# Hyena filters, their norms and two spectra placed in the second expert layer

**Trace summary.** One profiled execution on the slowest core, in us unless ns is written; L12 is line 12 of the kernel. 1 busy time (PEld: TensorE's weight loads), 2 busy tenths in 40 slices (PEclk: granted clock), 3 DMA queues, 4 the chain that ended last, 5 costly groups with the idle time before them and its releaser, 6 DMA issues.

```text
span 1732.5 us, 24690 instructions
## 1 busy us (share of the span) xinstructions
PE 1667.0 (96%) x9909; PEld 1025.9 (59%) x9909; DVE 757.6 (44%) x1488; ACT 334.7 (19%) x755; POOL 45.7 (3%) x86
## 2 busy tenths in 40 slices
PE   7999999999999999999999999999999999999998
PEld 3876644554444447888956445544444487778884
DVE  1658432222221215996773222221222457746864
ACT  1111400100000003561232001000000234321221
POOL 0100000000000000010000000000000000000000
PEclk9999999999999999999999999999999999999999
DMA  9978799999999998896358999999999886224421
GB/s 400 373 276 350 323 425 424 424 424 424 425 424 425 425 425 323 304 371 261 143 218 355 422 424 424 424 425 424 424 425 415 367 329 232 119 97 146 146 80 50
DMA packets 82091, 576.85 MB, mean 333 GB/s; under 512 B 9132, under 2 KB 11436, under 8 KB 12848
## 3 DMA queue, kind: packets, MB, share of 16 engines
q1 hardware_dynamic: 70992, 494.74, 69.4%
q0 software_dynamic: 10976, 80.43, 11.9%
HBM read 574.08 MB, written 1.06 MB: 332 GB/s over the span
## 4 chain that ended last, share of the span: by engine, by line
PE 65%; DMA 15%; SPq 12%; DVE 3%; ACT 2%; issue 2%; DVEq 0%; ACTq 0%
PE ps L340 62%; SPq L1638 10%; DMA slab<-in_moe_gu 9%; DMA cst<-in_moe_gu 3%; DMA wbuf<-in_moe_gu 2%; PE ps L344 2%; DMA wbuf<-in_ev_in 1%; ACT slab L347 1%; SPq L1660 1%; DVE hma L567 1%; PE ps L465 0%; SPq L1652 0%; DVE gds L788 0%; DMA wbuf<-in_ada 0%; SPq L633 0%
## 5 line engine op out<-in xcount | busy, mean ns | idle before, releaser
L340 PE MATMUL ps<-slab 128*128 128x128 f32 (+4 forms) x3672 | 564.1, 343 | 12.2 <-DMA slab<-in_moe_gu 7.9
L340 PEld LDWEIGHTS ps<-slab 128*128 128x128 f32 (+2 forms) x3672 | 353.4, 166 | 190.4 <-issue 166.5
L340 PE MATMUL ps<-hma,wbuf 128*128 128x256 f32 (+2 forms) x1584 | 352.1, 382 | 2.7 <-DVE hma L352 1.6
L340 PEld LDWEIGHTS ps<-hma,wbuf 128*128 128x128 f32 (+1 forms) x1584 | 292.7, 192 | 50.8 <-issue 9.4
L340 PE MATMUL ps<-wbuf,slab 128*32 128x512 f32 (+2 forms) x1048 | 298.7, 611 | 8.6 <-DMA wbuf<-in_moe_gu 8.6
L347 ACT ACTIVATE slab<-ps 128x256 f32<-128x256 f32 (+5 forms) x126 | 54.3, 439 | 845.8 <-PE ps L340 837.6
L340 PEld LDWEIGHTS ps<-wbuf,slab 128*32 128x32 f32 (+2 forms) x1048 | 91.2, 135 | 146.2 <-issue 129.4
L1906 DVE TENSOR_TENSOR slab<-ps,slab 128x256 f32<-128x256 f32 x44 | 18.7, 424 | 363.3 <-ACT slab L347 363.3
L567 DVE SCALAR_TENSOR_TENSOR hma<-wbuf,cs,hma 128x1024 f32<-128x1024 f32 x102 | 130.8, 1282 | 17.5 <-DMA wbuf<-in_ada 13.6
L340 PE MATMUL ps<-cst,slab 128*32 128x512 f32 (+5 forms) x532 | 127.8, 509 | 8.1 <-DMA cst<-in_moe_gu 8.0
L340 PE MATMUL ps<-hma,slab 128*32 128x512 f32 (+1 forms) x264 | 127.6, 625 | 5.9 <-DMA hma<-in_moe_gu 4.3
(11 more groups left out here) (296 smaller groups left out, 1437.5 us busy)
## 6 DMA issues: line engine op xcount, KB each, us to landing
wbuf<-in_moe_gu SPq DMA_DIRECT2D x121, 1024.0 KB, 22.1
wbuf<-in_ada POOLq DMA_DIRECT2D x60, 1024.0 KB, 7.0
slab<-in_moe_gu SPq DMA_DIRECT2D x45, 1024.0 KB, 25.3
cst<-in_moe_gu SPq DMA_DIRECT2D x41, 1024.0 KB, 24.0
wbuf<-in_moe_d SPq DMA_DIRECT2D x39, 1024.0 KB, 26.6
slab<-in_moe_d SPq DMA_DIRECT2D x35, 1024.0 KB, 25.3
hma<-in_moe_gu SPq DMA_DIRECT2D x31, 1024.0 KB, 24.2
wbuf<-in_od_in SPq DMA_DIRECT2D x30, 1024.0 KB, 5.4
```

The lines of the kernel that those rows point to most:

```text
L340: return e.matmul(o, lhsT, rhs, start=start, stop=stop, skip_group_check=skip)
```

**Timings so far.**

| | before |
|---|---|
| median of 3 runs | 1732.11 us |
| profiled execution | 1734.28 us, span 1732.5 us |
| PE busy | 1667.0 us (96%) |
| DVE busy | 757.6 us (44%) |
| ACT busy | 334.7 us (19%) |
| DMA | 576.85 MB, mean 333 GB/s |
| granted TensorE clock | 0.988 |

**Task.**

```python
def hyena_filters(L, w1, b1, w2, b2, w3, freq):
    ...
    emb = jnp.concatenate([t, jnp.cos(f * w), -jnp.sin(f * w)], axis=-1)
    fr = freq.astype(f32)
    hdn = jnp.sin(fr * (emb @ w1.astype(f32) + b1.astype(f32)))
    hdn = jnp.sin(fr * (hdn @ w2.astype(f32) + b2.astype(f32)))
    h = (hdn @ w3.astype(f32)).reshape(L, HY_ORDER, 2, HY_WIDTH)
    ...
    decay = jnp.exp(-t * jnp.abs(deltas))
    h = h * decay[:, None, None, :]
    h = h / (jnp.sum(jnp.abs(h), axis=(0, 2), keepdims=True) + EPS)
    zero = jnp.zeros((1, HY_ORDER, HY_WIDTH), f32)
    return jnp.concatenate([h[:, :, 0], zero, h[:0:-1, :, 1]], axis=0)

def fft_long_conv(z, kfull):
    L = z.shape[1]
    zf = jnp.fft.rfft(z, n=2 * L, axis=1)
    kf = jnp.fft.rfft(kfull, n=2 * L, axis=0)
    return jnp.fft.irfft(zf * kf[None], n=2 * L, axis=1)[:, :L]
```

**Change tried.** The filters are computed in blocks 10 to 19 of the second expert layer, by a table that names for each block and half what is done there. Seven places are given no expert weights from block 10 on, and hold the hidden layers, the filters, the absolute values and the constants that they need. The filters are now twelve products of 512 columns, and the two first spectra and the norms are done there too. Four spectra stay where they were. GpSimd loads decay, embedding, the last filter weights and a part of the cosines while the expert weights stream; the late load of constants ends before the embedding. The context, which is loaded in the last blocks, uses place 7 and not 11.

```diff
-        a_cT, a_csq = misc.rearrange("p (a b) -> p a b", b=256), S(1, 8, 256)
+        a_cT, a_csq = S(8, 8, 256), S(1, 8, 256)
...
-        CTX_PLACES, ctx_after = (11, 9), {}
+        CTX_PLACES, ctx_after = (7, 9), {}
+        FILTER_PLACES, FILTER_FROM = (12, 13, 6, 10, 8, 19, 11), 10
...
+                late = l == 1 and key[0] == "m_w" and key[2] >= BLOCKS[FILTER_FROM][0]
...
-                    if not (last and s in CTX_PLACES):
+                    if not (last and s in CTX_PLACES or late and s in FILTER_PLACES):
                         at[key] = s
...
+        f_k = [x.rearrange("p (q m n) -> p q m n", q=2, m=2) for x in (flat(wP[:, :, :]), wbuf[:, 7, :], misc)]
+        Y_FILT = [(c, m, q) for c in range(3) for m in range(2) for q in range(2)]
+        Y_SPEC = [(q, c) for q in range(2) for c in range(3)]
+        AHEAD = {(10, 1): ("first",), (11, 0): ("second",), (12, 1): (0,), (13, 0): (1, 2, 3), (13, 1): (4,), (14, 1): (5,),
+                 (15, 0): (6, 7, 8), (15, 1): (9,), (16, 1): (10,), (17, 0): (11,), (17, 1): ("K0",), (18, 1): ("sum",),
+                 (19, 0): ("K1",), (19, 1): ("turn",)}
...
+        def filters_pool(e):
...
+            e.wait_ge(*on("used", ctx_after.get(12)))
+            e.dma_start(f_dc, pair(columns("dc"))[:, :, 0:128]).then_inc(*G.arrive("f_a", "f_dc"))
+            e.wait_ge(*on("m_su", 1, 1))
+            e.dma_start(f_emb, columns("emb")[0:33, :]).then_inc(*G.arrive("f_b", "f_emb"))
+            e.dma_start(f_w3, A["hy_w3_2"]).then_inc(*G.arrive("f_c", "w3"))
+            e.dma_start(f_dec, columns("dec")).then_inc(*G.arrive("f_d", "f_dec"))
+
+        def ahead_pe(e, l, q, half):
+            for x in AHEAD.get((q, half), ()) if l == 1 else ():
...
+                else:
+                    c, m, q = Y_FILT[x]
+                    p = fill_bank(e, ("y_filt", x), ("y_fd", x))
+                    if x == 0:
+                        e.wait_ge(*on("y_hd", 1))
+                        e.wait_ge(*on("landed", "w3"))
+                    mm(e, p[:, :], y_hd[:, (1, 4)[q], m * 128:m * 128 + 128], f_w3[:, c * 512:c * 512 + 512], True,
+                       True).then_inc(*P.up("y_filt", x))
...
+        def ahead_dve(e, l, q, half):
...
+                    e.wait_ge(*on("y_filt", x))
...
+                    for a, n in (((0, 512),), ((0, 256), (256, 256)), ((0, 512),))[c]:
+                        d = m * 768 + (512 * c + a) % 768
+                        t = e.tensor_tensor(f_k[c][:, y, m, a:a + n], bank("y_filt", x)[:, a:a + n], f_dec[:, d:d + n], ALU.mult)
+                    t.then_inc(*V.up("y_fd", x))
...
                     if k == 4:
                         e.wait_ge(*on("m_xl", l, q, 1))
+                        ahead_pe(e, l, q, 0)
...
                     tables_pe(e, l)
+                ahead_pe(e, l, q, 1)
...
         def attn_pool(e):
+            filters_pool(e)
             e.wait_ge(*on("m_ys", 1, NB - 1, 1))
-            e.dma_start(cst[:, lo:], A["consts"][:, lo:]).then_inc(*G.arrive("c2", "late"))
+            used = at["icnt"][0] + at["icnt"][1]
+            e.dma_start(cst[:, lo:used], A["consts"][:, lo:used]).then_inc(*G.arrive("c2", "late"))
...
-            e.dma_start(y_w3, A["hy_w3_2"]).then_inc(*G.arrive("hw3", "w3"))
...
             turn(1)
-            for n in range(2):
-                filt_pe(e, n)
             weigh(1)
             turn(2)
-            for n in range(2, 4):
-                filt_pe(e, n)
             weigh(2)
...
         def hyena_pe(e):
-            for n, (q, c) in enumerate(Y_SPEC):
...
+            for n in range(2, 6):
+                if n == 5:
+                    banks.ids, banks.i = [6], 0
+                    rstd_pair_pe(e, "yx", hT)
+                    banks.ids, banks.i = [7, 0, 1, 3, 6, 5, 2, 4], 0
+                spectrum_pe(e, n, (DC, DS)[n // 3])
...
             def by_spectrum(o, f):
...
-                chain(e.tensor_tensor(y_t1, y_Z[f].rearrange("p (a b) -> p a b", a=2), y_KB[o][f], ALU.mult))
-                e.tensor_tensor(zr, zr, ki, ALU.mult)
-                chain(e.tensor_tensor(zi, zi, kr, ALU.mult))
+                for c, a, n, b in y_KP[o]:
+                    t = e.tensor_tensor(y_t1[:, :, b:b + n], zb[:, :, b:b + n], f_k[c][:, :, f, a:a + n], ALU.mult)
+                chain(t)
+                for c, a, n, b in y_KP[o]:
+                    e.tensor_tensor(zr[:, b:b + n], zr[:, b:b + n], f_k[c][:, 1, f, a:a + n], ALU.mult)
+                    t = e.tensor_tensor(zi[:, b:b + n], zi[:, b:b + n], f_k[c][:, 0, f, a:a + n], ALU.mult)
+                chain(t)
```

More of the change, by code:

```diff
@@ L1622, in moe_sp @@
                     s = ready.pop(0)
-                    if not (last and s in CTX_PLACES):
+                    if not (last and s in CTX_PLACES or late and s in FILTER_PLACES):
                         at[key] = s
-            for s in CTX_PLACES if l == 1 else ():
-                ctx_after[s] = [key for key in filled if at[key] == s][-1]
+            for s in CTX_PLACES + FILTER_PLACES if l == 1 else ():
+                ctx_after[s] = ([key for key in filled if at[key] == s] or [None])[-1]
             slots.ids, slots.i = [at[key] for key in filled], 0
@@ L1665, in moe_sp @@
             over(e, l, over_sp, Q)
+        y_hd = S(7, 2048)[:, 0:1280].rearrange("p (a n) -> p a n", a=5)
+        f_w3, f_dc = hma[:, 2, 0:1536], pair(hma[:, 2, 1536:1792])
+        f_dec, f_emb = hma[:, 0, 0:1536], hma[0:33, 0, 1536:1792]
+        f_abs = [S(7, 2048)[:, 1280:1792], S(2, 2048)[:, 1536:2048]]
+        f_ab, f_row = S(2, 1536), S(7, 384)
+        f_k = [x.rearrange("p (q m n) -> p q m n", q=2, m=2) for x in (flat(wP[:, :, :]), wbuf[:, 7, :], misc)]
+        Y_FILT = [(c, m, q) for c in range(3) for m in range(2) for q in range(2)]
@@ new lines, in build, with sin_act @@
+        Y_SPEC = [(q, c) for q in range(2) for c in range(3)]
+        AHEAD = {(10, 1): ("first",), (11, 0): ("second",), (12, 1): (0,), (13, 0): (1, 2, 3), (13, 1): (4,), (14, 1): (5,),
+                 (15, 0): (6, 7, 8), (15, 1): (9,), (16, 1): (10,), (17, 0): (11,), (17, 1): ("K0",), (18, 1): ("sum",),
+                 (19, 0): ("K1",), (19, 1): ("turn",)}
+        def sin_act(e, i):
+            e.wait_ge(*on("y_sx", i))
+            if i == 0:
+                afn(e, y_hd[0:64, 0, :], y_hd[0:64, 2, :], ACT.Sin).then_inc(*C.up("y_hd", 0))
+                return
+            afn(e, y_hd[:, 1, :], y_hd[:, 2, :], ACT.Sin)
+            afn(e, y_hd[0:64, 4, :], y_hd[0:64, 2, :], ACT.Sin)
+            afn(e, y_hd[64:128, 4, :], y_hd[64:128, 2, :], ACT.Sin, scale=-1.0).then_inc(*C.up("y_hd", 1, 0))
+            e.wait_ge(*C.now)
+            afn(e, y_hd[64:128, 1, 0:1], y_hd[64:128, 2, 0:1], ACT.Copy, scale=0.0)
+            afn(e, y_hd[0:64, 4, 0:1], y_hd[0:64, 2, 0:1], ACT.Copy, scale=0.0).then_inc(*C.up("y_hd", 1))
@@ new lines, in sin_dve, with chain @@
+        def sin_dve(e, i):
+            n = 128 if i else 64
+            x, k = y_hd[0:n, 2, :], y_hd[0:n, 3, :]
+            big, c1, pi = 12582912.0, 6.28125, 3.1415925
+            c2 = float(np.float32(2 * math.pi - c1))
+            def chain(t):
+                t.then_inc(*V.up("dve"))
+                e.wait_ge(*V.now)
+            e.wait_ge(*on(f"y_h{i + 1}"))
+            if i:
+                e.wait_ge(*on("y_hd", 0))
+            ts(e, x, bank(f"y_h{i + 1}")[0:n, 0:256], hyf[0:n, i:i + 1], hyf[0:n, 2:3], ALU.add,
+               ALU.mult).then_inc(*V.up(f"y_s{i + 1}"))
+            e.wait_ge(*V.now)
+            chain(ts(e, k, x, 1.0 / (2 * math.pi), big, ALU.mult, ALU.add))
+            chain(ts(e, k, k, big, None, ALU.subtract))
+            chain(e.scalar_tensor_tensor(x, k, -c1, x, ALU.mult, ALU.add))
+            chain(e.scalar_tensor_tensor(x, k, -c2, x, ALU.mult, ALU.add))
+            ts(e, x, x, pi, -pi, ALU.min, ALU.max).then_inc(*V.up("y_sx", i))
@@ new lines, in filters_pool, with columns @@
+        def filters_pool(e):
+            late = A["consts"]
+            def columns(name):
+                c0, n = at[name]
+                return late[:, c0:c0 + n]
+            e.wait_ge(*on("used", ctx_after.get(12)))
[4 more added lines that the diff above has]
+            e.dma_start(f_dec, columns("dec")).then_inc(*G.arrive("f_d", "f_dec"))
@@ new lines, in ahead_pe @@
+        def ahead_pe(e, l, q, half):
+            for x in AHEAD.get((q, half), ()) if l == 1 else ():
+                if x == "first":
+                    p = fill_bank(e, ("y_h1",), ("y_s1",))
+                    e.wait_ge(*on("landed", "f_emb"))
+                    e.wait_ge(*on("used", ctx_after.get(6)))
+                    mm(e, p[0:64, 0:256], hw1, f_emb, True, True).then_inc(*P.up("y_h1"))
+                elif x == "second":
+                    p = fill_bank(e, ("y_h2",), ("y_s2",))
+                    e.wait_ge(*on("y_hd", 0))
+                    for r in (0, 64):
+                        t = mm(e, p[r:r + 64, 0:256], hw2, y_hd[0:64, 0, :], True, True)
```

(210 more changed lines are left out.)

**Outcome.** Run time went down by 0.53%.

The changed kernel takes 1722.49 us (median of 6 runs, 1720.76 to 1724.61) against 1731.47 us before (6 runs, 1729.21 to 1734.84). The ratio is 0.9947, 95% interval 0.9933 to 0.996: about 9 us faster.

What follows compares the result with a forecast made beforehand. Second expert layer bound by weight traffic at 424 GB/s, the part from 1459 us on by TensorE; 1732.1 - 11.5 (behind the experts) + 4.1 (bytes) - 0.5 (attention loads) + 1 (places) = 1725 us, range 1714 to 1741.

Steps and rivals of the forecast that it cites:

- Filter products: Attention turns and output projection: sixteen products leave TensorE's chain, 11.1 us, with 2 us of waiting expected in gaps between turns.
- Two spectra: Ahead of the Hyena projections: four of twelve spectrum products leave, 3.6 us, of which some 3 turn into idle time.
- The norm sum and its transposes: Part behind the experts: these leave TensorE's chain too, about 1.5 us more.
- Hidden layers: Part from 1459 us on: the filters' first hidden layers leave TensorE's chain, 1.4 us.
- 0.5 us back from loads in the attention part: Attention part: the moved bytes leave it, where little waits for them, 0.5 us gained.
- Spectral products cut in more pieces: Spectral products, on the chain at 1.77 us each: cut in more pieces, 1 us lost in all.
- 4.1 us for 1.7 MB more in a full stream: Second expert layer: decay, last filter weights and cosines join the full stream at 424 GB/s, 4.1 us more.
- 1 us for fewer places: Second expert layer: seven places of twenty fewer should leave enough transfers queued; 1 us allowed.
- The way to the other side: Expert layer: in-order queue runs dry at the context's place and four-expert blocks, 18 us lost, 1742 us; any slowdown 0.25.
- The work itself free in the blocks: Expert layer: 16 us of TensorE work spread over ten blocks should fit into its idle time.

**Why the prediction was right: TensorE's own chain paid, the expert layer charged mostly for bytes.**

The forecast was 1725 us, from 1732.1 us, for a gain of about 7 us; the changed kernel took 1722.49 us against 1731.47 us, a gain of 9.0 us with a ratio of 0.9947 (0.9933 to 0.996). The main cause is the sixteen filter products that no longer stand in the attention turns and the output projection, where TensorE was the engine that ended last. That stage fell from 65.67 to 56.27 us, by 9.4 us. With sixteen useless products of the same width put back at the same places, and nothing else, it rose to 64.91 us, and the kernel took 1730.69 us, as much as before (ratio 0.9991, 0.998 to 1.0002).

Step by step:

- **Filter products, 11.1 us less 2 us lost in waits, so 9.1 us.** 9.4 us were measured, but both terms were too large and their errors nearly cancel. The 11.1 us are busy time, in which the ends of products are modelled. Two instructions of 0.32 us make one product, so sixteen are 10.3 us, and 0.9 us of it turned into waits. Behind each of the last two attention turns TensorE now waits for VectorE's copies, and then longer for ScalarE, since the products that stood there are gone.
- **Two spectra, 3.6 us of products but only 0.6 us of gain.** The step held, and even less came back. Around the norm the residual, the squares, the root and the scaling on VectorE and ScalarE set the pace; with two spectra less the Hyena projections start 9.4 us behind the residual and not 11.2 us, but then wait for VectorE at each pair of rows. The stage from the residual to the first turn of the Hyena input fell by 1.56 us. The norm sum and its transposes, forecast at 1.5 us, are 1.3 us of that by their busy time, which leaves 0.3 us for the spectra.
- **Hidden layers, 1.4 us.** The TensorE stretch in which they stood went from 35.20 to 33.65 us, so 1.5 us. That the size was right is luck: it was read from a row of 64-row products behind 1460 us, which are attention's pooling and stand in the changed kernel too. The hidden layers are six instructions at 1406.8 and 1421.3 us.
- **0.5 us back from loads in the attention part.** Undersized. The way from the expert layer to attention's pooling products fell by 2.8 us, and the 1.25 us that are not the hidden layers stand at one link of the chain, a load of 1 MB for VectorE's modulation sums. It took 6.26 us from issue to landing before and 5.00 us after. Whether fewer bytes do this stays open: in the kernel that kept the changed loads and left out the filter work the same link took 6.36 us.
- **Spectral products cut in more pieces, 1 us lost.** Mis-sized: from the first of them to the next TensorE stretch the chain went from 9.25 to 9.46 us, 0.2 us lost.
- **4.1 us for 1.7 MB more in a full stream.** The expert layer grew by 4.4 us. With 1.56 MB of those loads cut away and all the work kept it took 439.4 us, against 442.5 us on average for the three kernels with the full loads: 3.1 us for the bytes, with 1.0 us of scatter between these traces. Before it took 437.4 us.
- **1 us for fewer places.** With the seven places taken away from the kernel before, and nothing else, the layer took 438.5 us, 1.1 us more, which is no more than the scatter. The way to the other side that was named, an order of issue that runs dry with thirteen places and 18 us of lost stream, did not come: the changed kernel's stream stayed at 423 to 424 GB/s in all windows of 40 us from 1080 to 1360 us, and the wait for the context's place fell from 19.3 to 11.2 us. That experiment showed another price, though. Attention weights that go into the places of the last block were issued 7.3 us later, at 1378.5 us, together with 3008 KB of late constants, and the way from the last stretch of the layer to the next norm's products became 2.5 us longer. The changed kernel issues these weights as late, counted from the end of the layer, and yet needs 42.0 us there like the kernel before. Its late constants are 2112 KB, which is the likely reason; no run shows it alone.
- **The work itself free in the blocks.** It was. With the loads kept and all the work taken out the layer took 442.8 us, with the work 441.8 us. TensorE's waits for expert weights between 1090 and 1380 us were 16.1 us without the work and 9.5 us with it.

Put together, the stages give -9.8 us without the piece at the lower clock, close to the 9.0 us of the medians. By the medians the forecast gain was 2 us short. By the traces the missing part is in the cut spectral products, priced 0.8 us too high, the load ahead of the pooling products, 0.75 us too low, the expert layer, forecast at 5.1 us and measured at 4.4 us, and 0.3 us at the filter products. The gain does not come from the clock: of the timed runs whose mean granted clock was 0.992 or more, ten of the kernel before had a median of 1731.2 us and four of the changed one 1721.9 us.

**What to carry to other kernels.**

Ask of every piece of work which resource ends last where it stands, and move it to where another one does: here 16 us of TensorE work cost nothing beside a weight stream at 424 GB/s, and were worth 0.6 us per product behind it. What moves with the work is not free: each MB put in that stream cost about 2 us (3.1 us for 1.56 MB), so move arithmetic into a stage bound by loads, and keep its operands small or fetch them earlier. Work that fills a wait for other engines gives next to nothing back when it leaves; count the wait's length, not the work's.

**What the runs showed of the hardware that had not been expected.**

TensorE's granted clock fell after short waits on the chain. In the kernel before, it was 0.50 from 1460 us on and 0.89 in the window at 1466 us, after waits of 0.96 and 1.29 us and a few 64-row products, and 84 instructions took 25.28 us. The same 84 took 21.95 us at full clock in three of the other kernels, 23.64 us in the one with the products put back (clock 0.68 and 0.75 in two windows of 3 us), and again 25.28 us in the one with only the places changed, there after waits of 0.42 and 2.62 us. The kernel with the loads but no work had waits of 1.1 and 1.2 us there and kept its full clock, so the waits alone do not decide it. What does, and how often timed runs pay these 3.3 us, stays open. They are most of the reason why the two spans are 12.9 us apart and the medians 9.0 us.

A stream with fewer places ran as fast. With thirteen places and not twenty SyncE waited for TensorE to release a place thirty times between 1090 and 1400 us, 123.4 us in all and 11.0 us at the longest, and the stream still kept 423 to 424 GB/s.
